# Conditioning weights as moving operand in four column groups, selector products for columns and gates, all first loads issued at once

## Chip, cores and metric

One Trainium2 chip, all 8 cores. Each core computes one of the 8 batch items; nothing passes between cores. The metric is the device time of the slowest core in microseconds.

## What is computed

A backbone of 4 layers over 2,048 latent and 256 context tokens of width 1,024. Each layer is modulated by a conditioning vector (one for the item, one for all context tokens), mixes tokens, and ends in a gated residual and a layer norm. Layers 0 and 2 mix by gated linear attention (GLA) in both directions, layers 1 and 3 by a two-dimensional neighbourhood attention (NA). The part that the change is about:

```python
def adaln(cond, w, b):
    m = jax.nn.silu(cond) @ w + b
    return jnp.split(m, 3, axis=-1)
...
    for i in range(DEPTH):
        sh_l, sc_l, gt_l = adaln(cond_lat, ada_w[i], ada_b[i])
        sh_c, sc_c, gt_c = adaln(cond_ctx, ada_w[i], ada_b[i])
        h_lat = x * (1 + sc_l) + sh_l
        h_ctx = ctx * (1 + sc_c) + sh_c
        ...
        x = layer_norm(ALPHA * x + gt_l * y_lat, ln_g[i], ln_b[i])
```

So a layer needs a product of two vectors of 1,024 with a matrix of 1,024 x 3,072: shift, scale and gate. It is the same for all tokens.

## The kernel before

Bass, one instruction stream for each engine, with semaphores written out by hand. A core's 2,304 tokens are 18 tiles of 128.

**Conditioning units.** A layer's 3,072 columns are 24 slices of 128. For each slice (`ada`, 1,024 x 128 floats, 512 KB, rows of 512 bytes) the unit `col(g)` (line 465) makes 8 f32 products, one per 128 rows: the weights are the stationary operand, the two conditioning vectors (`ccs`) the moving one, with two columns. The result, 128 values by 2, lies across the partitions; VectorE adds the bias (line 1011) and writes `mcol`. Each f32 product is two records in the trace. Slices 0 to 15 are shift and scale and are needed across the partitions, since the token tiles are transposed when they are modulated (`to_hT`). Slices 16 to 23 are the gate, needed as a row on every partition (`gtb`) where the output product is scaled. That is `gate` (lines 474, 784 and 1034): VectorE writes the 128 values onto a diagonal (`gdiag`), TensorE multiplies it by ones, ScalarE copies the result, in four parts of four products.

**Order.** The units of layer 0's shift and scale stand at the start (line 762). All others are spread over the layer before: `jobs` lists for layer l its own 8 gate slices, the 4 gate parts, and the next layer's 16 slices. In GLA (line 619) two jobs stand at the end of each of the iterations from 0 on; in NA one job stands in the third and fourth of each four token tiles (`na_ring`), each head pair having 18 tiles (16 in the last layer). SP loads slice g+2 when slice g has been multiplied (line 1493), into two buffers.

**The start.** SP loads the constants and 11 of the x tiles (512 KB each); ScalarE issues the small vectors and 9 of layer 0's 16 slices, then makes the sigmoid of the conditioning vector, then issues the rest as buffers come free; POOL issues the first GLA layer's weights. TensorE multiplies 16 slices, then transposes x in 9 pairs of tiles (line 492), which ScalarE and VectorE modulate into `hT`. The first layer's first product is line 538.

**The stages.** GLA: 25 steps over 4 heads and 5 groups of tiles, the two directions of neighbouring heads in one pass; attention line 571, transposes 576, state 585, cumulative sums 566, projections 546 and 553. NA: 8 head pairs; scores line 709 (two heads in the two row halves of the array), projections 641 and 649, weighted sums 724, exponentials on ScalarE (line 948), a DMA transpose of them on SP. After each mixer the output product, line 753, then norm and store.

## Time and profile before

| | us |
|---|---|
| median of two timed runs | 3326.41 (3312.2 to 3340.63) |
| the profiled execution | 3216.6 |
| its span (slowest core; others from 3189.0) | 3214.7 |
| TensorE busy | 2337.4 (73%) |
| VectorE busy | 1725.2 (54%) |
| ScalarE busy | 1499.8 (47%) |
| POOL busy | 1075.4 (33%) |
| stages on that core: start | 0 to 150 |
| GLA layer 0, output product | 150 to 705, to 816 |
| NA layer 1, output product | 816 to 1600, to 1725 |
| GLA layer 2, output product | 1725 to 2280, to 2415 |
| NA layer 3, output product | 2415 to 3105, to 3214.7 |

A page of the profile gives one execution on its slowest core. PE is TensorE, PEld its weight loads, DVE VectorE, ACT ScalarE, SP the engine that issues DMAs; a q behind a name is its sequencer, which waits or issues. The granted clock is a share of 2.4 GHz.

### The profile page before, as it was taken

What the parts mean: (1) busy time and instruction counts of PE and PEld (TensorE: products, weight loads), DVE (VectorE), ACT (ScalarE), POOL (GpSimd) and SP (SyncE); (2) the same over time, 40 slices, a digit from 0 to 9 for tenths busy, and PEclk for the clock granted to TensorE, in tenths of its full rate; (3) what the DMA queues carried; (4) which work ended last, traced back from release to release, by engine and by line L of the source; (5) the groups of instructions that cost most, each with busy time, mean ns of one, the idle gap of its engine ahead of it and who ended that gap; (6) DMA issues with size and microseconds to landing.
All of it is one profiled execution on the core that took longest, in us unless ns stands there. A gap on an engine that the chain in (4) does not pass through costs nothing.

```text
span 3214.7 us, 62367 instructions; the slowest of 8 cores (3189.0 to 3214.7 us)
## 1 busy us (share of the span) xinstructions
PE 2337.4 (73%) x20272; PEld 1701.9 (53%) x20272; DVE 1725.2 (54%) x3835; ACT 1499.8 (47%) x3162; POOL 1075.4 (33%) x871
## 2 busy tenths in 40 slices
PE   2886888777587776667576778887776777676665
PEld 2765777654365554445343557766544554444432
DVE  0244545659355445555584444456692455565557
ACT  0334545664345344555444345467542355555543
POOL 1033545668400111110075335455672111111019
PEclk9987888989788778888698778798886788888877
DMA  8242423135586888876745414231445878888774
GB/s 184 87 96 62 87 73 75 28 74 168 92 140 118 138 131 122 121 117 115 141 145 120 108 51 86 71 68 21 101 158 88 132 115 125 120 124 125 129 129 170
DMA packets 725116, 350.01 MB, mean 109 GB/s; under 512 B 563840, under 2 KB 678848, under 8 KB 724800
## 3 DMA queue, kind: packets, MB, share of 16 engines
q1 hardware_dynamic: 599056, 299.60, 43.5%
q0 software_dynamic: 108672, 37.96, 11.0%
q10 hardware_dynamic: 17072, 8.48, 1.0%
q8 instruction: 169, 2.77, 0.4%
q14 instruction: 147, 1.20, 0.1%
HBM read 215.06 MB, written 36.70 MB: 78 GB/s over the span
## 4 chain that ended last, share of the span: by engine, by line
PE 38%; DVE 17%; issue 13%; DMA 9%; POOL 9%; ACT 6%; SPq 3%; ACTq 2%; DVEq 1%; POOLq 0%
PE psum L471 6%; PE psum L649 6%; DMA arena<-arena 5%; PE psum L641 5%; PE psum L546 5%; SPq L1545 3%; DVE t L1240 3%; PE psum L553 3%; POOL arena L1449 3%; PE psum L724 2%; PE psum L566 2%; DVE xt L1280 2%; PE psum L709 2%; DVE t L1245 2%; DMA arena<-natab 2%
## 5 line engine op out<-in xcount | busy, mean ns | idle before, releaser
L948 ACT ACTIVATE arena<-t,nm 128x832 bf16<-128x832 f32 (+1 forms) x544 | 512.7, 943 | 594.4 <-DVE nm L1249 300.4
L1240 DVE CUSTOM_DVE_ANT_0 t<-psum,arena 128x832 f32<-128x832 f32 x416 | 391.9, 976 | 131.8 <-PE psum L709 118.8
L709 PE MATMUL psum<-arena,UT 64*128 64x256 bf16 (+4 forms) x1536 | 156.7, 310 | 283.7 <-DVE nm L1249 222.9
L1435 POOL DMA_DIRECT2D arena<-na_w_in x64 | 57.1, 901 | 816.8 <-PE psum L649 816.8
L724 PE MATMUL psum<-arena 128*128 128x64 bf16 (+1 forms) x3520 | 230.9, 203 | 127.2 <-DMA arena<-arena 126.4
L649 PE MATMUL psum<-arena,hT 128*128 128x128 bf16 x4480 | 313.1, 235 | 0.0
L641 PE MATMUL psum<-hT,arena 128*128 128x512 bf16 (+1 forms) x1216 | 291.7, 391 | 23.2 <-DMA arena<-na_w_in 23.2
L553 PE MATMUL psum<-arena,hT 128*128 128x256 bf16 x2304 | 292.3, 287 | 16.6 <-DVE lnb L1094 16.0
L649 PEld LDWEIGHTS psum<-arena,hT 128*128 128x128 bf16 x4480 | 288.4, 107 | 16.3 <-issue 7.7
L753 PE MATMUL psum<-arena,UT 128*128 128x512 bf16 x1120 | 268.6, 400 | 37.5 <-DVE t L1277 22.5
L724 PEld LDWEIGHTS psum<-arena 128*128 128x128 bf16 (+1 forms) x3520 | 182.7, 102 | 209.1 <-issue 153.0
L1245 DVE CUSTOM_DVE_ANT_0 t<-psum,arena 128x256 f32<-128x256 f32 (+7 forms) x288 | 135.1, 511 | 268.6 <-POOL arena L1449 233.0
L553 PEld LDWEIGHTS psum<-arena,hT 128*128 128x128 bf16 x2304 | 231.5, 102 | 61.8 <-issue 22.4
L471 PE MATMUL psum<-ccs,adaW 128*128 128x2 f32 x1344 | 200.1, 282 | 70.4 <-DVE ccs L1302 62.3
L709 PEld LDWEIGHTS psum<-arena,UT 64*128 64x128 bf16 x1536 | 64.5, 100 | 337.4 <-issue 308.4
L471 PEld LDWEIGHTS psum<-ccs,adaW 128*128 128x128 f32 x1344 | 197.6, 235 | 71.8 <-issue 70.7
L1477 POOL TENSOR_TENSOR arena<-arena,lnb 128x1024 f32<-128x1024 f32 x70 | 171.2, 2445 | 141.2 <-ACT arena L984 141.0
L1449 POOL TENSOR_SCALAR arena<-arena 128x1280 f32<-128x1280 f32 x32 | 109.7, 3439 | 319.7 <-DMA arena<-natab 319.7
L753 PEld LDWEIGHTS psum<-arena,UT 128*128 128x128 bf16 x1120 | 113.5, 103 | 184.4 <-issue 73.0
L1479 POOL TENSOR_TENSOR arena<-arena,lnb 128x1024 f32<-128x1024 f32 x70 | 193.2, 2760 | 10.0
L641 PEld LDWEIGHTS psum<-hT,arena 128*128 128x128 bf16 x1216 | 116.1, 104 | 150.8 <-issue 40.4
L546 PE MATMUL psum<-hT,arena 128*128 128x512 bf16 (+1 forms) x640 | 183.0, 448 | 17.7 <-DMA arena<-gla_w_in 14.2
(130 smaller groups left out, 4174.8 us busy)
## 6 DMA issues: line engine op xcount, KB each, us to landing
adaW<-ada_w SPq DMA_DIRECT2D x80, 512.0 KB, 4.5
xs<-arena SPq DMA_DIRECT2D x54, 512.0 KB, 2.9
arena<-natab SPq DMA_DIRECT2D x32, 640.0 KB, 5.4
xt<-xs SPq DMA_DIRECT2D x35, 512.0 KB, 4.2
lnb<-rope SPq DMA_DIRECT2D x32, 512.0 KB, 5.3
xt<-xt SPq DMA_DIRECT2D x128, 128.0 KB, 2.3
arena<-na_w_in POOLq DMA_DIRECT2D x64, 256.0 KB, 6.6
arena<-xin SPq DMA_DIRECT2D x22, 512.0 KB, 5.7
```

Source lines behind the costliest of these rows:

```text
L471: ins = e.matmul(pa[:, 2 * j:2 * j + 2], lhsT=ada_buf(g)[:, k, :], rhs=ccs[:, k, :], start=k == 0, stop=k == KC - 1)
L546: ins = e.matmul(pb[:, 0:n], lhsT=Wqk[:, k, j * 128:(j + 1) * 128], rhs=hT[:, k, a:a + n], start=k == 0, stop=k == KC - 1)
L553: ins = e.matmul(pb[:, i * 256:(i + 1) * 256], lhsT=hT[:, k, tk(t)], rhs=W[:, k, :], start=k == 0, stop=k == KC - 1)
L641: ins = e.matmul(ps_u[:, 0:n], lhsT=Wp[:, 4 * (p % 2) + w, k, :], rhs=hT[:, k, a:a + n], start=k == 0, stop=k == KC - 1)
L649: ins = e.matmul(ps_u[:, i * 128:(i + 1) * 128], lhsT=hT[:, k, tk(t)], rhs=Wp[:, 4 * (p % 2) + w, k, :], start=k == 0, stop=k == KC - 1)
L709: ins = e.matmul(S[hp][:, c0:c0 + m], lhsT=UT[hs, p, tk(t)], rhs=KT[hs, p % 2, key:key + m], start=True, stop=True)
L724: ins = e.matmul(ps[6][:, o:o + 64], lhsT=PT[0:m, 3 * hp + (n - 1) % 3, c * 128:(c + 1) * 128], rhs=V[0:m, (p % 2) * NT + v, hp * 64:hp * ...
L753: ins = e.matmul(ps[2 * (ti % 2) + nh][:, :], lhsT=UT[:, k, tk(t)], rhs=wout[k][:, nh * 512:(nh + 1) * 512], start=k == 0, stop=k == KC - 1)
L948: e.activation(out=E[:, 2 * hp + (n + 1) % 2, 0:cols], in_=Sx[:, hp, 0:cols], func=AF.Exp, scale=-1.0, bias=nm[:, (n + 1) % T, hp:hp + 1], ...
L1240: e.tensor_tensor_reduce(out=Sx[:, hp, c0:c0 + m], in0=S[hp][:, c0:c0 + m], in1=tab[:, 2 * (p % 2) + hp, tc:tc + m], scale=1.0, scalar=3.0 ...
L1245: e.tensor_tensor_reduce(out=Sx[:, hp, c0:c0 + m], in0=S[hp][:, c0:c0 + m], in1=tab[:, 2 * (p % 2) + hp, tc:tc + m], scale=1.0, scalar=3.0 ...
L1449: e.tensor_scalar(out=tab[:, 2 * (p % 2) + hp, :], in0=tab[:, 2 * (p % 2) + hp, :], scalar1=-1.0, scalar2=None, op0=ALU.mult).then_inc(*g_ ...
```

## The change

A slice becomes two units. `row(g)`: the conditioning vectors, widened with zeros to 32 columns (`ccp`), are the stationary operand, and the slice itself the moving one, 128 columns. The 8 products go to four groups of 32 output partitions in turn, two products summed in each. ScalarE copies the 128x128 result to `arow`; rows 0 and 1 of each group of 32 hold partial sums of the two conditionings. `col(g)` then sums the four groups by one product: for shift and scale `arow` is the weights and a selector of two columns the moving operand; for the gate two selectors, each with 128 equal columns, are the weights, so that the sum comes out on all partitions, and VectorE adds it to `gtb`, which SP has filled with the gate's bias at the layer's head (`gate_bias`). `gate` and `gdiag` go. A layer's jobs are then 24 rows and 24 columns, the column of a slice one job behind the next slice's row.

At the start all 16 slices have buffers, and 17 of the 18 x tiles (in the space of buffers that aren't used yet). SP issues the even slices and the constants, then x; ScalarE the odd slices; POOL's loads wait until the last two slices have landed. SP's loads of layer 0 wait for the last transpose.

```diff
-    cst = np.concatenate([np.eye(128), C_in, C_ex, s <= t, s > t, np.ones((128, 128))], 1).astype(np.float32)
+    sel = [s % 32 == c for c in range(2)]
+    cst = np.concatenate([np.eye(128), C_in, C_ex, s <= t, s > t] + [np.broadcast_to(c, (128, 128)) for c in sel] + sel, 1).astype(np.float32)
...
-    gdiag = sb("gdiag", [128, 4, 128], F32)
+    ccp = sb("ccp", [128, KC, 32], F32)
+    arow = sb("arow", [128, 2, 128], F32)
...
-    x0 = [XR[:, i, :] for i in range(9)] + [xt[:, 0, :], xt[:, 1, :]]
     off[0] = adaI0
-    adaI = carve(F32, 7, KC, 128)
-    ada0 = [adaW[:, 0, :, :], adaW[:, 1, :, :]] + [adaI[:, i, :, :] for i in range(7)]
+    adaI = carve(F32, 14, KC, 128)
+    XP = carve(F32, 2, D)
+    XU = UT[:, :, :].rearrange("p k t -> p (k t)").bitcast(F32)[:, 0:9 * D].rearrange("p (a b) -> p a b", a=9)
+    x0 = [XU[:, i, :] for i in range(9)] + [a[:, i, :] for a in (xt, lnb, XP) for i in range(2)] + [t1[:, i, 0:D] for i in range(2)]
+    ada0 = [adaW[:, 0, :, :], adaW[:, 1, :, :]] + [adaI[:, i, :, :] for i in range(14)]
...
-        todo = [("col", first + k) for k in range(8)]
-        todo += [("gate", 2 * cond + half) for cond in range(2) for half in range(2)]
+        cols = [first + k for k in range(8)]
         if l + 1 < DEPTH:
             first = len(ada_cols)
             ada_cols += [(l + 1, j) for j in range(16)]
-            todo += [("col", first + k) for k in range(16)] + [("sc1", l + 1)]
+            cols += [first + k for k in range(16)]
+        todo = []
+        for i, g in enumerate(cols):
+            todo += [("row", g)] + ([("col", cols[i - 1])] if i else [])
+        todo += [("col", cols[-1])] + ([("sc1", l + 1)] if l + 1 < DEPTH else [])
         jobs.append(todo)
-
+    gate_col = lambda l: [g for g, (l_, j) in enumerate(ada_cols) if l_ == l and j == 23][0]
+
+    first_units = [("row", 0)] + [u for g in range(1, 16) for u in (("row", g), ("col", g - 1))] + [("col", 15)]
...
-    ada_slot = lambda g: g % 9 if g < 16 else g % 2
+    ada_slot = lambda g: g if g < 16 else g % 2
...
-        def col(g, pa):
-            l, j = ada_cols[g]
+        def row(g, pa):
+
             pe.wait_ge(d_ada[ada_slot(g)], g)
             pe.wait_ge(v_cond, 2)
             for k in range(KC):
-                ins = e.matmul(pa[:, 2 * j:2 * j + 2], lhsT=ada_buf(g)[:, k, :], rhs=ccs[:, k, :], start=k == 0, stop=k == KC - 1)
-            ins.then_inc(*p_col(g))
-
-        def gate(l, part, pa):
-            if part:
-                pe.wait_ge(a_gate, l, part - 1)
-            else:
-                pe.wait_ge(v_col, jobs[l][7][1])
-            for jj in range(4):
-                pe.wait_ge(v_gd, l, part, jj)
-                e.matmul(pa[:, jj * 128:(jj + 1) * 128], lhsT=onesf, rhs=gdiag[:, jj, :], start=True,
-                         stop=True).then_inc(*p_gate(l, part, jj))
+                c = 32 * (k % 4)
+                ins = e.matmul(pa[c:c + 32, 0:128], lhsT=ccp[:, k, :], rhs=ada_buf(g)[:, k, :], start=k < 4, stop=k >= 4)
+            ins.then_inc(*p_row(g))
+
+        def col(g, pa):
+
+            l, j = ada_cols[g]
+            pe.wait_ge(a_row, g)
+            if j < 16:
+                e.matmul(pa[:, 0:2], lhsT=arow[:, g % 2, :], rhs=selc, start=True, stop=True).then_inc(*p_col(g))
+            else:
+                for c in range(2):
+                    ins = e.matmul(pa[:, c * 128:(c + 1) * 128], lhsT=selb[c], rhs=arow[:, g % 2, :], start=True, stop=True)
+                ins.then_inc(*p_col(g))
...
         pe.wait_ge(d_cst, 0)
-        for g in range(16):
-            if g >= 8:
-                pe.wait_ge(v_col, g - 8)
-            col(g, ps[g % 8])
+        for i, (kind, g) in enumerate(first_units):
+            if i >= 8:
+                pe.wait_ge(*((a_row if first_units[i - 8][0] == "row" else v_col), first_units[i - 8][1]))
+            (row if kind == "row" else col)(g, ps[i % 8])
...
-        def gate(l, part, pa):
-            cond, half = part // 2, part % 2
-            act.wait_ge(p_gate, l, part, 3)
-            e.activation(out=gtb[:, cond, half * 512:(half + 1) * 512], in_=pa, func=AF.Copy).then_inc(*a_gate(l, part))
+        def row(g, pa):
+
+            act.wait_ge(p_row, g)
+            if g >= 2:
+                act.wait_ge(p_col, g - 2)
+            e.activation(out=arow[:, g % 2, :], in_=pa[:, 0:128], func=AF.Copy).then_inc(*a_row(g))
...
-        for g in range(16):
-            if g == 9:
-                act.wait_ge(d_ccs, 0)
-                e.activation(out=cct[:, :, :], in_=ccs[:, :, :], func=AF.Exp, scale=-1.0).then_inc(*a_cond(0))
-            if g >= 9:
-                act.wait_ge(p_col, g - 9)
+        for g in range(1, 16, 2):
             e.dma_start(out=ada_buf(g), in_=ada_w[0, :, g * 128:(g + 1) * 128].rearrange("(k p) c -> p k c", p=128)).then_inc(*d_ada[ada_slot(g)](g, by=16))
+        act.wait_ge(d_ccs, 0)
+        e.activation(out=cct[:, :, :], in_=ccs[:, :, :], func=AF.Exp, scale=-1.0).then_inc(*a_cond(0))
+        for i, (kind, g) in enumerate(first_units):
+            if kind == "row":
+                row(g, ps[i % 8])
...
+            if j >= 16:
+                dve.wait_ge(d_gb, l)
+                part = gtb[:, :, (j - 16) * 128:(j - 15) * 128]
+                return e.tensor_tensor(out=part, in0=pa[:, 0:256].rearrange("p (a b) -> p a b", a=2), in1=part, op=ALU.add).then_inc(*v_col(g))
             dve.wait_ge(d_adab, 0)
-            e.tensor_scalar(out=mcol[:, l % 2, j, :], in0=pa[:, 2 * j:2 * j + 2], scalar1=adab[:, l * 24 + j:l * 24 + j + 1],
+            e.tensor_scalar(out=mcol[:, l % 2, j, :], in0=pa[:, 0:2], scalar1=adab[:, l * 24 + j:l * 24 + j + 1],
                             scalar2=None, op0=ALU.add).then_inc(*v_col(g))
...
-        def gate(l, part):
-            cond, half = part // 2, part % 2
-            for jj in range(4):
-                j = half * 4 + jj
-                dve.wait_ge(v_col, jobs[l][7][1])
-                if part:
-                    dve.wait_ge(p_gate, l, part - 1, jj)
-                elif l:
-                    dve.wait_ge(p_gate, l - 1, 3, jj)
-                e.tensor_scalar(out=gdiag[:, jj, :], in0=ident, scalar1=mcol[:, l % 2, 16 + j, cond:cond + 1], scalar2=None,
-                                op0=ALU.mult).then_inc(*v_gd(l, part, jj))
...
-            dve.wait_ge(a_gate, l, 3)
+            dve.wait_ge(v_col, gate_col(l))
...
+        e.memset(ccp[:, :, :], 0.0).then_inc(*v_cond(3))
...
-        e.tensor_tensor(out=ccs[:, :, :], in0=ccs[:, :, :], in1=cct[:, :, :], op=ALU.mult).then_inc(*v_cond(2))
-        for g in range(16):
-            col(g, ps[g % 8])
+        dve.wait_ge(v_cond, 3)
+        e.tensor_tensor(out=ccp[:, :, 0:2], in0=ccs[:, :, :], in1=cct[:, :, :], op=ALU.mult).then_inc(*v_cond(2))
+        for i, (kind, g) in enumerate(first_units):
+            if kind == "col":
+                col(g, ps[i % 8])
...
+            else:
+                pool.wait_ge(d_ada[14], 14)
+                pool.wait_ge(d_ada[15], 15)
...
-                sp.wait_ge(p_col, g - 2)
+                sp.wait_ge(p_row, g - 2)
                 e.dma_start(out=ada_buf(g), in_=ada_w[l, :, j * 128:(j + 1) * 128].rearrange("(k p) c -> p k c", p=128)).then_inc(*d_ada[ada_slot(g)](g, by=16))
...
+            else:
+                sp.wait_ge(p_tr, -1, NQ - 1, 1)
+            gate_bias(l)
             e.dma_start(out=normg[:, :], in_=gla_ng[l // 2].partition_broadcast(128)).then_inc(*d_ng(l, by=16))
...
             sp.wait_ge(p_y, l - 1, NT - 1, 1)
+            gate_bias(l)
...
+        def gate_bias(l):
+
+            if l:
+                sp.wait_ge(v_y, l - 1, NT - 1, 1)
+            for c in range(2):
+                e.dma_start(out=gtb[:, c, :], in_=adabr[l, 2 * D:3 * D].partition_broadcast(128)).then_inc(*d_gb(l, by=16))
...
-        e.dma_start(out=cst[:, :], in_=cst_d).then_inc(*d_cst(0, by=16))
+        for g in range(0, 16, 2):
+            e.dma_start(out=ada_buf(g), in_=ada_w[0, :, g * 128:(g + 1) * 128].rearrange("(k p) c -> p k c", p=128)).then_inc(*d_ada[ada_slot(g)](g, by=16))
+            if g == 0:
+                e.dma_start(out=cst[:, :], in_=cst_d).then_inc(*d_cst(0, by=16))
         for t in range(NT):
-            if t >= 11:
-                sp.wait_ge(p_tr, -1, (t - 11) // 2, 1)
-            e.dma_start(out=x0[t % 11], in_=xin[tk(t), :]).then_inc(*d_xt[t % 11](-1, t, by=16))
+            if t >= len(x0):
+                sp.wait_ge(p_tr, -1, (t - len(x0)) // 2, 1)
+            e.dma_start(out=x0[t % len(x0)], in_=xin[tk(t), :]).then_inc(*d_xt[t % len(x0)](-1, t, by=16))
```

## Rows read from the trace of the kernel before

**Rows 1.** Stretches A:B (us): length, TensorE and weight-load busy, line 471 alone, clock, DMA
```profile
0.00:150.00 150.00, 54.75 (x256) 54.69 (x256) 1.00 0.59 145
150.00:705.00 555.00, 58.93 (x384) 58.92 (x384) 0.84 0.31 69
...
816.00:1600.00 784.00, 49.08 (x384) 47.18 (x384) 0.80 0.77 122
...
2415.00:3105.00 690.00, 18.90 (x128) 18.32 (x128) 0.81 0.79 120
```
**Rows 2.** Stretches, line 481 alone (the gate products), the same columns
```profile
150.00:705.00 555.00, 8.53 (x32) 7.20 (x32) 0.84 0.31 69
...
816.00:1600.00 784.00, 4.52 (x32) 3.87 (x32) 0.80 0.77 122
```
**Rows 3.** Two stretches of line 471 alone, at two granted clocks
```profile
367.09:370.61 3.52, 3.52 (x32) 3.43 (x31) 1.00 0.30 32
422.52:429.48 6.96, 6.96 (x32) 6.87 (x32) 0.50 0.26 77
```
**Rows 4.** The chain in order of time: start us, us, what
```profile
4.17 16.85 ACTq L997
...
62.32 54.76 PE psum L471 x256
...
123.87 1.08 PE psum L492 x8
...
149.75 7.94 PE psum L538 x40
...
406.36 3.57 PE psum L566 x32
...
827.74 10.79 DMA arena<-na_w_in
...
855.86 8.05 PE psum L649 x144
```
**Rows 5.** Stretches of the first GLA layer: PE, PEld, DVE, ACT, POOL busy, clock, DMA
```profile
240.50:370.50 130.00, 98.89 (x729) 78.29 (x729) 63.95 (x143) 62.19 (x138) 55.70 (x67) 0.82 0.28 65
370.50:519.00 148.50, 132.48 (x924) 109.69 (x925) 66.71 (x151) 74.20 (x166) 66.26 (x74) 0.78 0.33 76
519.00:624.00 105.00, 84.56 (x673) 64.91 (x674) 66.22 (x141) 65.81 (x153) 62.69 (x71) 0.91 0.26 59
```
**Rows 6.** Stretches of the two NA layers, head pairs with and without units
```profile
872.20:1270.80 398.60, 297.72 (x3242) 223.56 (x3242) 198.94 (x541) 180.29 (x372) 41.60 (x25) 0.81 0.81 130
1270.80:1519.50 248.70, 172.99 (x2124) 122.66 (x2124) 143.24 (x375) 133.40 (x276) 28.76 (x16) 0.85 0.76 116
2464.80:2649.30 184.50, 138.51 (x1484) 102.28 (x1484) 93.00 (x247) 85.53 (x166) 20.77 (x13) 0.81 0.76 121
2649.30:3030.90 381.60, 264.09 (x3350) 185.62 (x3350) 223.80 (x565) 205.94 (x406) 49.28 (x28) 0.85 0.82 123
```
**Rows 7.** DMA queues from 28 to 32 us: packets, MB, share of 16 engines
```profile
q10 hardware_dynamic: 1098, 0.56, 68.2%
q0 software_dynamic: 1100, 0.23, 61.7%
```
**Rows 8.** DMA queues from 56 to 60 us, ScalarE's queue
```profile
q10 hardware_dynamic: 1055, 0.53, 47.7%
```
**Rows 9.** DMA queues from 124 to 132 us, SP's queue
```profile
q1 hardware_dynamic: 644, 2.37, 90.4%
```
**Rows 10.** DMA queues from 0 to 62 us, POOL's queue
```profile
q0 software_dynamic: 6368, 1.67, 27.8%
```
**Rows 11.** Instructions in order of time, TensorE from 1112.0 us: start us, us
```profile
1111.85 0.59 PE L471 MATMUL psum<-ccs,adaW 128*128 128x2 f32 x4
1112.37 0.53 PE L709 MATMUL psum<-arena,UT 64*128 64x512 bf16 x6
```
**Rows 12.** Line 814's copies: duration ns min/median/max, first and last start
```profile
L814 ACT ACTIVATE UT<-psum x16: 377/384/385, 159.0 to 2091.5; 128x256 bf16<-128x256 f32 x16
```

More of the change, by code:

```diff
@@ L435, in build @@
     d_cst, d_ccs, d_adab, d_w1, d_w2, d_ng, d_wo = (sig("d_" + n) for n in ("cst", "ccs", "adab", "w1", "w2", "ng", "wo"))
-    d_ada = [sig("d_ada%d" % i) for i in range(9)]
-    d_xt = [sig("d_xt%d" % i) for i in range(11)]
+    d_ada = [sig("d_ada%d" % i) for i in range(16)]
+    d_xt = [sig("d_xt%d" % i) for i in range(17)]
     d_xst = [sig("d_xst%d" % i) for i in range(3)]
-    d_lnc = sig("d_lnc")
+    d_lnc, d_gb = sig("d_lnc"), sig("d_gb")
     d_ln = [sig("d_ln%d" % i) for i in range(2)]
@@ L524, in gla_free @@
                 pe.wait_ge(v_col, u[1])
-            elif kind == "gate":
-                pe.wait_ge(a_gate, l, u[1])
+            elif kind == "row":
+                pe.wait_ge(a_row, u[1])
         def gla_unit(l, u, pb):
@@ L531, in gla_unit @@
                 return col(u[1], pb)
-            if kind == "gate":
-                return gate(l, u[1], pb)
+            if kind == "row":
+                return row(u[1], pb)
             _, s, x, j = u
@@ L660, in na_unit @@
                 col(p, ps_u)
-            elif kind == "gate":
-                gate(l, p, ps_u)
+            elif kind == "row":
+                row(p, ps_u)
         def na_unit_free(l, unit):
@@ L678, in na_unit_free @@
                 pe.wait_ge(v_col, unit[1])
-            elif kind == "gate":
-                pe.wait_ge(a_gate, l, unit[1])
+            elif kind == "row":
+                pe.wait_ge(a_row, unit[1])
         def na(l):
@@ L856, in gla @@
                 for u in its[i]:
-                    if u[0] == "gate":
-                        gate(l, u[1], ps[bank[u]])
+                    if u[0] == "row":
+                        row(u[1], ps[bank[u]])
         def freed(l, s):
@@ L927, in na_unit @@
                              func=AF.Copy).then_inc(*a_u(l, *unit[1:]))
-            elif kind == "gate":
-                gate(l, unit[1], ps_u)
+            elif kind == "row":
+                row(unit[1], ps_u)
         def na(l):
@@ L1107, in gla @@
                         col(u[1], ps[bank[u]])
-                    elif u[0] == "gate":
-                        gate(l, u[1])
                     elif u[0] == "sc1":
@@ L1191, in na_unit @@
                 col(unit[1], ps_u)
-            elif kind == "gate":
-                gate(l, unit[1])
             elif kind == "sc1":
@@ L1519, in gla @@
                 for u in its[i]:
-                    if u[0] == "col":
+                    if u[0] == "row":
                         ada(u[1] + 2)
```

30 lines of the change are left out of this document (16 added, 14 removed).

## Prediction

> **What bounds the kernel now.** I read the chain that ended last by line first: the conditioning products (line 471) head it, though they yield only a few columns of results. Then that line alone, by stage: busy 55 us in the first 150 us, 59 in the first GLA layer (the second repeats it), 49 and 19 in the two NA layers [rows 1]. One unit is 8 f32 products, 16 records of 128x128 weights against 2 columns; the gate products (line 481) add 8.5 us a GLA layer and 4.5 a NA layer [rows 2].
>
> The clock decides what a unit costs. 32 records took 3.52 us in a stretch granted 1.00 (2.4 GHz) and 6.96 in one granted 0.50 (1.2 GHz) [rows 3]: 1.76 or 3.48 us a unit. The first stretch reads 1.00 [rows 1], but its 256 records took 54.76 us [rows 4], 214 ns each: it ran at 1.2 GHz whatever that row says. TensorE had been idle for 62 us before.
>
> Third, the start in order of time [rows 4]. ScalarE is held while issuing weight loads (one issue took 16.85 us), and its sigmoid stands behind them, so products begin at 62.32 us; 16 units follow, then 9 pairs of token tiles are transposed, and the first layer begins at 149.75. Loads, products and transposes stand one after another.
>
> Last, stretches with and without units, otherwise the same work. GLA, five iterations each, cut at the first attention product [rows 5]: 130.0 us with 6 units and the gate products, 148.5 with 10 units, 105.0 with none. The first and third run in one direction; the second runs in the other and forms a second set of cumulative sums, 36 products of two records at 112 ns (32 took 3.57 us [rows 4]), 8 us. So the units cost 25.0 and 148.5-8-105 = 35.5 us there; for the first 8 units I take their PE time, 14 us. Together 74.5 us a GLA layer for 67.4 us of PE (58.9+8.5): 1.1 us of span per us of PE. NA [rows 6]: four head pairs with units 398.6 us, three without 248.7, so 398.6-4x82.9 = 67 us for 53.6 of PE (49.1+4.5), 1.25 per us; in the last layer 184.5-2x76.3 = 32 us for 23.4, 1.36 per us.
>
> **The change, part by part.**
>
> *The start.* ScalarE now issues 8 of the 16 ada loads; SP gets 8, ahead of its x tiles; POOL's loads wait for the last two. Two queues of 512-byte packets run side by side. Alone, ScalarE's moved 0.53 MB in 4 us [rows 8]; beside POOL's it moved 0.56 MB while the other had as many packets [rows 7]. So a queue gets 1,050 to 1,100 packets in 4 us whether or not another runs: 512 KB per 3.8 us on each, eight loads in 31 us, with the constants, the lead-in and the latency 36 us. The Trainium skill ("DMA: Bandwidth & Descriptors", Issuing engines are not separate DMA queues) says against this that issuing from several engines saves only sequencer time, since all run on the same 16 engines; the rows disagree, as one such queue leaves half of the engines' time free (47.7% [rows 8]). By that rule the loads would take 16x3.8 = 61 us. ScalarE is free some loads before the last one lands, so products begin at 28 to 37 us instead of 62.3.
>
> Then x: 18 tiles of 512 KB. Alone SP's queue moved 2.37 MB in 8 us [rows 9], 1.8 us a tile; beside POOL's packets I take 2.0, so the last lands at 36+36+2 = 74 us and the layer starts at about 77. A pair was transposed in (149.75-117.1)/9 = 3.6 us [rows 4], less than two tiles' 4.0, so x sets the pace if the products are done by about 50 us. Gain 149.75-77 = 72 us. Bounds: 80 (x at 1.76 us, loads done at 33) and 43 (all ada loads one behind the other).
>
> POOL's loads start 35 us later. Their 6,368 packets [rows 10] get one turn for each of x's 320 per 4 us, some 3,000 by 74 us, then 1,100 in 4 us: in by 86 us. Line 538's weights are first among them, the query weights are wanted 8 us after 77. That covers it; without cover it costs some 5 us.
>
> *Row unit* (for a column unit): again 8 products and 16 records, now 128x32 weights and 128 moving columns, into four column groups, which no row of before has. From above: 16 records at the 112 ns of the full-width f32 product, 1.8 us; transposing records of 128 f32 columns are no shorter, 1.08 us for 8 [rows 4]. From below: four groups at once, a quarter, 0.45 us. Nearest is the pair of row groups in NA: six products of together 1,664 columns held 0.53 us [rows 11], where 144 products of 128 columns took 8.05 us [rows 4], so 1,664 one after another would be 0.73 us. Groups do overlap. But each f32 product is two records in one group; if records start in order, the second holds back the next group, so two run at once: 16x112/2 = 0.9 us, which I take. Changing the tile shape costs too: line 709 starts 0.07 us later behind four records of line 471 (4x0.11 us) than a fifth would [rows 11]; with the way back I take 0.2 us. Row: 1.1 us, ends 0.65 and 2.0.
>
> The Trainium skill ("TensorE: Matmul & The Clock Gate", Part 3: Packing small matmuls) says that a weight load overlaps running products only where the row group differs; these four share one. No run here shows it; by that rule the records go one by one.
>
> *Column product.* Two records for a modulation column, 0.22 us; four, 0.45 us, for a gate column. A layer of 24 columns: 24x1.1+16x0.22+8x0.45 = 33.5 us of PE. The gate's diagonals, broadcast products, copies and their waits go.
>
> *GLA*: 33.5x1.1 = 37 us instead of 74.5; 75 us gained in two layers (ends 99 and 28). Units now stand in every iteration; those without had PE idle a fifth of the time (84.6 of 105.0 us busy [rows 5]), which is cover; without it the factor 1.1 stands.
>
> *NA*: 33.5x1.25 = 42 instead of 67; last layer (8x1.1+8x0.45)x1.36 = 17 instead of 32. 40 us gained (ends 59 and 3).
>
> *ScalarE copies* of 128x128 f32, one a row: between nothing and the 0.38 us of 128x256 [rows 12]; 0.3. PE asks for the copy one unit later, so only ScalarE's own time counts, and that in NA alone, where exponentials fill its steps: 32 copies, half on the path, 5 us (0 to 10). VectorE's column additions replace as many small ones: nothing, covered by its idle time.
>
> *Gate bias.* SP issues 2x512 KB at the head of each layer, ahead of the rope or bias tables, which are wanted later than POOL's weights. In layer 0 it follows the last transpose and is not wanted for iterations. In the others its 16 packets per engine stand beside POOL's weights, on whose landing the layer starts (10.79 us [rows 4]); at the 180 ns per 4 KB packet that the x rate gives, 3 us each, three layers, 9 us (0 to 9).
>
> **Sum** on the profiled execution: 72+75+40-5-9 = 173 us; its span goes from 3214.7 to 3042 us, 3216.6 to 3044 with what lies around it. The two timed runs, median 3326, were 3.4% longer than that execution. Subtracted from them, 3153; scaled by 0.946, 3147. I forecast 3150 us.
>
> **Rivals.** 0.60 for the forecast, gains 144 to 238 us, 3085 to 3180.
>
> *Rows one record after another*, 2.0 us: products end at 64 us and the pairs need 32 more, start gain 53; GLA 28, NA 3, less 14: 70 us, 3256. For: each record loads its own weights. Against: row groups overlap. 0.17.
>
> *The two queues share one rate*: start gain 43, total 144, 3182. For: the second queue in the row was POOL's with smaller packets, not SP's. 0.10.
>
> *PE stays at 1.2 GHz in row units, though they overlap*: 2.8 us with the column product; start gain 45, layers nothing, less 14: 31 us, 3295. For: 55 us of two-column products never raised the clock. Against: 128-column transposes next in the chain went at 135 ns a record. 0.08.
>
> *Slower: rows neither overlap nor reach 2.4 GHz*. 16x223 ns and the switch, 3.8 us a row, in every layer. GLA: (24x3.8+16x0.43+8x0.9)x1.1 = 116, 41 us lost in each; NA 64 and 19 lost; start gain 23, less 14: 156 lost, 3480. In general the layers gain 248-29-94r us for a row of r us; with a start worth 40 all is lost from r = 2.6, and 2% from 3.3. 0.05.
>
> **How the numbers follow.** About 2%, 66 us, is what a measurement of this kernel can tell from no change. Faster: the forecast, the shared queues and half of the one-by-one case (70 us stands on the border), 0.60+0.10+0.09 = 0.79. Same: that case's other half and the slow clock, 0.16. Slower: 0.05. The range goes from the upper ends, 238 us, to the one-by-one case with the spread of the runs (14 us): 3085 to 3270. 0.87 of the chance lies in those cases; sizes missed in them take the rest.
>
> **What would show it.** ScalarE's sigmoid at 25 to 35 us; line 538's first product near 77; SP's and ScalarE's ada packets at about 1,050 per 4 us each; a row's 16 records within 0.9 us at 2.4 GHz; GLA stretches near 110 us in one direction and 118 in the other; NA head pairs of 88 to 90 us for six of eight. Wrong if a row's records stand 110 ns apart, if the first products run at 1.2 GHz, or if a layer's first product comes over 3 us later after its POOL loads.

## The result and the profile after

The changed kernel takes 3052.2 us (median of 11 runs) where the kernel before takes 3229.6 (10 runs). In some executions of either kernel part of the chip's cores have a lower granted clock and the time is some per cent longer, so ratios here and below compare the other executions alone: 0.9439, 95% interval 0.9407 to 0.9471, so the changed kernel is faster by 5.6%. The profiled execution went from 3216.6 us to 3052.2. The two timed runs shown ahead of the prediction (3312.2 and 3340.63 us) are the longest of the ten: of eight further runs of the kernel before, seven took 3212.4 to 3248.5.

Where the time went, stage by stage. A stage goes from the first product of its kind to the first of the next one. For each of these marks the median over the eight cores is taken, and a stage is the difference of two of them, in us. The low-rank product (line 538 before, 551 after) is a GLA layer's first. "Head" is a layer's output product up to the next layer's first projection or low-rank product.

| stage | before | after | gained | in the sum of the prediction |
|---|---|---|---|---|
| start, to the first low-rank product | 148.0 | 98.0 | 50.0 | 72 |
| GLA layer 0 | 556.9 | 521.0 | 35.9 | 37.5 |
| head of layer 1 | 134.2 | 141.5 | -7.3 | -3 |
| NA layer 1 | 767.1 | 714.7 | 52.4 | 25 |
| head of layer 2 | 134.1 | 137.2 | -3.1 | -3 |
| GLA layer 2 | 556.9 | 519.7 | 37.2 | 37.5 |
| head of layer 3 | 133.3 | 141.8 | -8.5 | -3 |
| NA layer 3 | 669.4 | 652.2 | 17.2 | 15 |
| last output product | 104.3 | 104.1 | 0.2 | 0 |
| ScalarE's copies, in the NA layers | | | | -5 |
| whole | 3204.2 | 3030.2 | 174.0 | 173 |

The sum meets the whole within 1 us, but its terms do not: the start gave 22 us less, the heads lost 10 more, NA layer 1 gave 27 more and the copies took nothing of the 5. That they cancel is luck.

The new row units alone by stage (line 483), slowest core: stretch, length, TensorE busy, clock, DMA share, GB/s. These lines answer to [rows 1], where the old products held 54.75, 58.93, 49.08 and 18.90 us.

```profile
0.00:98.00 98.00, 17.04 (x256) 1.00 0.91 221
98.00:628.00 530.00, 16.35 (x384) 0.88 0.34 75
770.00:1488.00 718.00, 15.46 (x384) 0.82 0.80 129
...
2286.00:2946.00 660.00, 5.82 (x128) 0.82 0.81 124
```

One such unit in layer 1, in order of time (start us, us, engine, line):

```profile
913.00 0.88 PE L737 MATMUL psum<-arena 128*128 128x64 bf16 x14
913.81 0.65 PE L483 MATMUL psum<-adaW,ccp 128*32 128x128 f32 x16
914.38 0.53 PE L722 MATMUL psum<-arena,UT 64*128 64x512 bf16 x6
```

From its start to that of the next product a row unit holds TensorE for 0.57 us, changes of tile shape and all. An old unit took 1.76 or 3.48 us [rows 3].

GLA layer 0, the same five-iteration stretches as [rows 5] (130.0, 148.5 and 105.0 us there): length, then busy time of PE, PEld, DVE, ACT and POOL, clock, DMA.

```profile
186.30:297.20 110.90, 86.14 (x703) 64.28 (x700) 59.94 (x129) 59.70 (x139) 55.40 (x68) 0.86 0.32 72
297.20:425.80 128.60, 99.92 (x856) 79.00 (x853) 64.25 (x146) 74.22 (x169) 66.15 (x75) 0.89 0.34 67
425.80:539.60 113.80, 89.74 (x767) 67.98 (x764) 65.07 (x144) 70.85 (x165) 64.39 (x72) 0.91 0.30 71
```

The third stretch had no units before and holds five rows and five columns now: 8.8 us longer.

NA layer 1, three of its eight head pairs, the same columns. They answer to [rows 6], where a pair with units took 99.6 us on average and one without 82.9:

```profile
803.90:894.90 91.00, 63.83 (x794) 44.23 (x794) 48.03 (x125) 46.12 (x97) 10.48 (x7) 0.86 0.88 137
981.00:1067.90 86.90, 63.52 (x782) 44.15 (x782) 48.55 (x129) 45.20 (x97) 10.37 (x7) 0.83 0.86 137
1325.30:1405.30 80.00, 56.99 (x708) 40.34 (x708) 48.24 (x129) 44.55 (x93) 7.79 (x4) 0.86 0.59 113
```

The first two have units, the third has none. Six pairs hold them now instead of four.

The chain in time on the slowest core (start us, us, what), answering to [rows 4]:

```profile
5.70 7.17 ACTq L1006
...
26.28 4.36 ACTq L1006
30.67 31.71 DMA arena<-ada_w
65.82 3.66 PE psum L505 x16
97.67 9.62 PE psum L551 x40
...
750.32 19.71 DMA arena<-na_w_in
...
1613.08 13.01 DMA arena<-gla_dec_w
...
2270.85 15.20 DMA arena<-na_w_in
```

Two things stand out. The last conditioning slice (line 1006, ScalarE's queue) took 31.71 us to land, at 62.4 us. And the wait for the first weights of layer 1, 10.79 us in [rows 4], is 19.71 now.

### The profile page after: what moved, and what is told of

The parts are those of the page before. It is cut to its first block, busy times and chain, and to the rows that moved or that the text cites. A ratio compares the mean times of both kernels' runs of the same rounds, so it can differ in the third digit from the quotient of the medians.

```text
span 3050.6 us, 62773 instructions; the slowest of 8 cores (3014.5 to 3050.6 us)
## 1 busy us (share of the span) xinstructions
PE 2163.3 (71%) x20400; PEld 1510.7 (50%) x20400; DVE 1695.6 (56%) x3772; ACT 1513.9 (50%) x3242; POOL 1076.2 (35%) x871
## 4 chain that ended last, share of the span: by engine, by line
PE 32%; DVE 19%; issue 14%; DMA 14%; POOL 10%; ACT 6%; SPq 3%; ACTq 1%; DVEq 1%; POOLq 0%
DMA arena<-arena 6%; PE psum L662 6%; PE psum L654 5%; PE psum L559 5%; PE psum L579 3%; DVE t L1242 3%; POOL arena L1457 3%; SPq L1557 3%; PE psum L737 3%; DVE xt L1282 2%; PE psum L722 2%; DMA arena<-natab 2%; DVE t L1247 2%; DVE bst L1285 2%; POOL arena L1485 2%
## 5 line engine op out<-in xcount | busy, mean ns | idle before, releaser
L654 PE MATMUL psum<-hT,arena 128*128 128x512 bf16 (+1 forms) x1216 | 284.0, 383 | 38.2 <-DMA arena<-na_w_in 38.2
L662 PE MATMUL psum<-arena,hT 128*128 128x128 bf16 x4480 | 305.5, 232 | 0.0
L559 PE MATMUL psum<-hT,arena 128*128 128x512 bf16 (+1 forms) x640 | 169.0, 422 | 32.4 <-DMA arena<-gla_w_in 22.4
L898 ACT ACTIVATE arena<-arena,Dm 128x256 bf16<-128x256 f32 x136 | 69.4, 512 | 202.0 <-DVE arena L1168 151.2
L1434 POOL TENSOR_SCALAR arena<-arena,Dm 128x256 bf16<-128x256 f32 x136 | 139.3, 1034 | 76.9 <-DVE arena L1168 49.3
```

Source lines behind the costliest of these rows:

```text
L559: ins = e.matmul(pb[:, 0:n], lhsT=Wqk[:, k, j * 128:(j + 1) * 128], rhs=hT[:, k, a:a + n], start=k == 0, stop=k == KC - 1)
L654: ins = e.matmul(ps_u[:, 0:n], lhsT=Wp[:, 4 * (p % 2) + w, k, :], rhs=hT[:, k, a:a + n], start=k == 0, stop=k == KC - 1)
L662: ins = e.matmul(ps_u[:, i * 128:(i + 1) * 128], lhsT=hT[:, k, tk(t)], rhs=Wp[:, 4 * (p % 2) + w, k, :], start=k == 0, stop=k == KC - 1)
```

## Experiments

Every kernel here starts from the changed one. Stage times are taken as in the table, from one profiled execution each. The unedited changed kernel, profiled a second time, gave stages up to 5.2 us off the table's (layer 1 709.5, start 96.9, the three heads 416.8 in sum against 420.5), so a smaller difference shows little by itself.

### The start: what holds it at 98 us

Two suspects. ScalarE's last slices land late: from 28 us on, SP issues x behind its slices. The queues in two stretches of 4 us (packets, MB, and the sum of the packets' times as a share of 16 engines): first 32 to 36 us, both still loading slices:

```profile
q1 hardware_dynamic: 951, 0.48, 54.6%
q10 hardware_dynamic: 858, 0.43, 37.0%
```

Then 52 to 56 us, x on SP's queue (q1), slices on ScalarE's (q10):

```profile
q1 hardware_dynamic: 314, 1.16, 83.1%
q10 hardware_dynamic: 264, 0.13, 14.1%
```

Packet for packet the queues take turns, but x's packets are 4 KB and the slices' 512 B: the slices fall from 0.43 MB in 4 us to 0.13. The Trainium skill ("DMA: Bandwidth & Descriptors", Queues, rings and completion order) says that each of the 16 engines goes round its queues a whole packet at a time; these rows agree. The other suspect is TensorE's wait for the sigmoid, the first line of its waits in the start (us, times, longest):

```profile
PE psum L483 <- DVE ccp L1306: 38.3, 1, 38.3
...
PE psum L483 <- DMA arena<-ada_w: 1.9, 1, 1.9
```

**x held back** until slices 13 and 15 have landed:

```diff
+        sp.wait_ge(d_ada[13], 13)
+        sp.wait_ge(d_ada[15], 15)
         for t in range(NT):
...
             e.dma_start(out=x0[t % len(x0)], in_=xin[tk(t), :])...
```

> The changed kernel, with SyncE's x loads held until slices 13 and 15 of the first conditioning weights have landed. Two causes could set the changed kernel's start, whose first low-rank product comes at 98 us (median of the cores): (A1) the last slices on ScalarE's queue landed at 48.8 and 62.4 us because x's transfers took turns with them; (A2) the row units begin only at 38.3 us, behind ScalarE's issues and its sigmoid, and take 1.53 us each, so that sixteen end at 62.8 us in any case. By A1 alone the slices land by about 44 us, the last row unit ends by 47 and the first low-rank product comes at 79 to 82. By A2 alone, or by both together, the slices land by about 44 us but the last row unit still ends at 61 to 63 us and the first low-rank product stays at 96 to 99. If neither holds (the loads are limited by memory) slice 15 still lands after 58 us.

All slices had landed by 40.3 us (62.8 in the changed kernel), so two queues did load 8.4 MB in 40 us. The last row unit still began at 57 to 60 us, and the start went from 98.0 to only 93.9: the row units, begun at 34 to 37 us, set it. Having the slices in time is worth 4 us at most, with x now landing at 80 to 90 us (73 to 79 in the changed kernel).

**Odd slices issued by GpSimd**, so that ScalarE is free for its sigmoid:

```diff
 # ScalarE
-        for g in range(1, 16, 2):
+        for g in range(1, 2):
             e.dma_start(out=ada_buf(g), in_=ada_w[0, ...])
 # GpSimd
+        for g in range(3, 16, 2):
+            e.dma_start(out=ada_buf(g), in_=ada_w[0, ...])
```

> The changed kernel, with slices 3 to 15 of the odd half of the first conditioning weights issued by GpSimd, so that ScalarE issues only slice 1 ahead of its sigmoid and the row units can begin as soon as the weights land; x is not held. By A2 alone (late row units set the start) the rows begin at about 10 to 15 us, follow the slices, and the first low-rank product comes at 79 to 84 us. By A1 alone or by both together, x still takes turns with the last odd slices, which land at 55 to 65 us, and the first low-rank product stays at 94 to 99.

84.9 us, with all slices in by 38.9: 9 us more than having them in time alone, since this edit brings both the slices and the row units forward. Late row units are the larger cause. But the units did not follow the slices from 10 us on. TensorE's waits in the start of this kernel:

```profile
PE psum L483 <- DMA adaW<-ada_w: 16.9, 1, 16.9
PE psum L483 <- DVE ccp L1306: 10.0, 1, 10.0
```

The sigmoid is ready at 10 us; the second row then waits 16.9 us for slice 1, alone on ScalarE's queue. Its queues from 16 to 20 us show why:

```profile
q0 software_dynamic: 266, 0.96, 79.3%
q10 hardware_dynamic: 265, 0.14, 11.7%
q1 hardware_dynamic: 264, 0.13, 11.0%
```

Equal packets again, but GpSimd's queue (q0) carries the same slices in packets of 4 KB: seven times the bytes of its neighbours.

**Both edits**, GpSimd's odd slices and x held:

> Both edits at once: odd slices 3 to 15 issued by GpSimd, and x held until slices 13 and 15 have landed. If A1 and A2 both hold, each hiding the other, this alone brings the start down: slices landed by about 44 us, last row unit by 47, the nine transpose steps of 3.2 us behind it, first low-rank product at 78 to 82 us (98 in the changed kernel). If either one alone is the cause, it gives the same as the run with that edit. If x, held back, becomes the bound (9.4 MB at the 220 to 320 GB/s that the changed kernel's x loads reached, from 44 us on), the first low-rank product comes at 80 to 92.

86.0 us, no better than without the hold. The second row again waited 16 us for slice 1; and on four of the cores x, held back, landed only at 81 to 82 us; three of them started last, at 88 us. GpSimd's slices, in packets as large as x's, gained nothing from the hold.

**Slices 2 to 15 on GpSimd's queue**, x held until slice 13:

```diff
 # SP: only slice 0;  ScalarE: only slice 1
 # GpSimd
+        for g in range(2, 16):
+            e.dma_start(out=ada_buf(g), in_=ada_w[0, ...])
```

> The changed kernel with slices 2 to 15 of the first conditioning weights issued by GpSimd, whose transfers of the same slices went in packets of 4 KB at 240 to 250 GB/s, against 512 B packets on SyncE's and ScalarE's queues, in the run with the odd slices on GpSimd; x is held until slice 13 has landed. There the row units began in earnest only at 28 us, when slice 1, starved on ScalarE's queue, had landed, and then took 1.53 us each. Theory: packets of one size in one queue land in order, one slice each 2.1 us from about 6 us on, the row units follow them, the last ends at 38 to 42 us, and the nine transpose steps or x itself (9.4 MB at 300 GB/s from 33 us on) bring the first low-rank product at 68 to 75 us (84.9 with the odd slices alone on GpSimd). Rival: the memory that eight cores share allows no more than 250 GB/s a core; then x lands at 72 to 76 and the first low-rank product comes at 76 to 82.

81.9 us, the rival's number but not its reason: all slices had landed at 36.5 us, but slice 1, on ScalarE's queue, only at 24.6, so the rows after the first began at 25 us and their 1.53 us steps set the end. The last version (below) puts slice 1 in the same queue.

### The heads of the layers: the gate bias

```diff
 # SP, NA layer (GLA likewise: at i == -1)
             sp.wait_ge(p_y, l - 1, NT - 1, 1)
-            gate_bias(l)
...
+                    if n == 0:
+                        gate_bias(l)
                     for unit in extra.get(n, []):
```

> The changed kernel, with the two gate bias loads of each layer moved from the layer's head to a later place on SyncE's queue: in a neighborhood layer behind the first token tile's transposes, in a linear-attention layer behind its second iteration. Theory: the heads of layers 1, 2 and 3 (first output product to the first projection or low-rank product: 141.5, 137.2 and 141.8 us, before the change 134.2, 134.1 and 133.3) are longer because this load shares the DMA with GpSimd's first weights; then they fall to 134 to 136, 134 to 135 and 133 to 136, some 17 us in sum, and the layers themselves stay within 2 us. Rival: something else in the head is later (the gate's last column, the stores of x); then the three heads stay at 140 to 143, 136 to 138 and 140 to 143. Second rival: the load costs the same wherever it stands; then the layers grow by 5 to 9 us each.

The heads took 134.3, 132.1 and 133.5 us, in sum 20.6 less than in the changed kernel and 1.7 less than before the change; the four layers took 523.1, 709.2, 518.9 and 652.7 us. The waits of [rows 4]'s kind in its chain (slowest core):

```profile
744.43 11.30 DMA arena<-na_w_in
...
1592.76 9.90 DMA arena<-gla_dec_w
...
2247.28 9.38 DMA arena<-na_w_in
```

So the bias loads cost some 20 us at the heads (17 against the second profile of the changed kernel) and next to nothing elsewhere.

### The units in the layers

**One column group** for all eight products:

```diff
-                c = 32 * (k % 4)
-                ins = e.matmul(pa[c:c + 32, 0:128], ..., start=k < 4, stop=k >= 4)
+                ins = e.matmul(pa[0:32, 0:128], ..., start=k == 0, stop=k == KC - 1)
```

> The changed kernel with all eight products of a row unit in one column group (output partitions 0 to 31 only, one accumulation), and the ScalarE copy of those 32 rows alone. In the changed kernel the sixteen records of a unit start four at a time, 6 to 7 ns apart, the next four some 95 ns later (195 ns in the start). Theory: the four column groups work side by side, and that is what makes the unit short; then the sixteen records follow one another, first to last start 1.4 to 1.5 us instead of 0.37 (about 3 instead of 0.66 in the start), layer 1's pairs with units go from 85 to 86 us to 89 to 92, the layer from 715 to 735 to 750, each linear-attention layer from 520 to 530 to 545, and the start from 98 to 125 to 135 us. Rival: the order of the operands alone makes it short, the groups add nothing; then a unit stays under 0.5 us in the layers and every stage stays within 3 us.

The unit in layer 1 (core 2), with the product after it:

```profile
926.77 1.93 PE L482 MATMUL psum<-adaW,ccp 128*32 128x128 f32 x16
928.63 0.53 PE L721 MATMUL psum<-arena,UT 64*128 64x512 bf16 x6
```

It holds TensorE for 1.86 us against 0.57, so the column groups do work side by side. Layer 1 grew by 18.5 us (733.2), layer 3 by 8 (661.7 against 653.6, cores 0 to 3, since cores 4 and 5 had the clock at half throughout that layer). 24 units of 1.29 us more are 31 us of TensorE: a microsecond of it cost 0.6 us in layer 1. The GLA layers did not grow, against the expectation. The eight cores' median of the first, 528.1 us, holds four cores whose clock stood at half for 353 us of it and more; the other four took 512 to 522 (511 to 530 in the changed kernel). The second took 509 to 514 on all cores (516 to 528). On these cores the clock was at half for 72 to 95 us of a GLA layer, where in the changed kernel it was for 101 to 135: more work for TensorE went with a higher clock there. That the clock alone made up for the longer units is not shown.

The start went to 105.3 and not to 125, as nearly all units there ran at the higher clock too. The records of the row units there (slowest core; duration ns min/median/max, first and last start) were in this kernel

```profile
L482 PE MATMUL psum<-arena,ccp x224: 272/273/297, 42.0 to 72.0; 128*32 128x128 f32 x112
```

and in the changed kernel

```profile
L483 PE MATMUL psum<-arena,ccp x224: 394/418/422, 40.7 to 63.2; 128*32 128x128 f32 x112
```

In the one-group run the records first follow one another 213 ns apart, then 109, as in [rows 3] at half clock (217) and at full (110); in the changed kernel the next four come after 213. So in one group, each unit keeping TensorE busy longer, the clock had risen from 1.2 to 2.4 GHz by 42 us, and on all eight cores by the third unit. In four groups it stayed at 1.2 GHz to the end of the units on six cores; on cores 1 and 5 eight of the sixteen units ran at 2.4 GHz, and their start was no shorter for it (98.1 and 96.8), as the last slice landed at 61.5 to 62.8 us there too.

**The old order of operands** for the 16 column slices of a layer, everything else as changed:

```diff
+            if ada_cols[g][1] < 16:
+                for k in range(KC):
+                    ins = e.matmul(pa[:, 0:2], lhsT=ada_buf(g)[:, k, :], rhs=ccp[:, k, 0:2], start=k == 0, stop=k == KC - 1)
+                return ins.then_inc(*p_row(g))
...
-                e.matmul(pa[:, 0:2], lhsT=arow[:, g % 2, :], rhs=selc, ...)
+                e.matmul(pa[:, 0:2], lhsT=ident, rhs=arow[:, g % 2, 0:2], ...)
...
```

> The changed kernel with the column slices (16 of a layer's 24 units, all 16 of the start) computed in the old order of operands again: the weight slice stationary, two moving columns, eight products accumulated; the copy takes two columns, and the column product multiplies by the identity. The eight gate slices keep the new form, loads and queues are as changed. Theory: in layer 1 the old products cost twice, by their own time (3.5 us at full clock, 7.0 at half) and by the clock, which is granted at half speed for 29 to 43 us of each of its four pairs with units before the change and for 22 to 28 us of each pair after it; then pairs 3 to 6, which hold the sixteen units, go from 85 to 86 us to 98 to 108, with half speed for 30 to 43 us of each, and the layer from 715 to 765 to 800; each linear-attention layer goes from 520 to 540 to 560, layer 3 stays at 650 to 654, and the start goes from 98 to 165 to 195 us. Rival: layer 1's gain came from the gate units and the even spread over six pairs; then its pairs stay under 90 us and the layer under 730.

Start 129.7, GLA layers 539.6 (537 without cores 6 and 7, whose clock was at half for most of it) and 533.1, layer 1 733.5, layer 3 650.1. The expectation took the 32 records of [rows 3] for one unit; they are two. With 1.76 and 3.48 us a unit the start comes out right (16 steps of 3.84 us), but layer 1 grew by 19 us only, short of the expectation and just past its rival: pairs 3 to 6 took 89.6 to 90.9 us. So the old form was not all of layer 1's cost. The next two runs take the other difference: where the units stand.

**Units two to a slot in the NA layers** (the kernel before had one; but its unit was a whole column, where the changed kernel alternates rows and columns):

```diff
-                elif i % 4 >= 2 and ada:
-                    ex.append(ada.pop(0))
+                elif i % 4 >= 2:
+                    for _ in range(2):
+                        if ada:
+                            ex.append(ada.pop(0))
```

> The changed kernel with the units of the neighborhood layers set two to a slot, so that layer 1's 49 stand in its first three or four head pairs (as in the kernel before, which had one unit a slot there) instead of six. Theory: the new units are so short that their density costs nothing; pairs 1 to 3, with 8 row and 8 column units each, take 92, 87 to 89 and 87 to 89 us (90.7, 85.7 and 86.2 in the changed kernel), pairs 4 to 6 fall to 80 to 84, and layer 1 stays at 711 to 719 us. Rival: it was the spread over six pairs that brought layer 1 its gain beyond what the prediction gave; then pairs 1 to 3 go to 95 to 105 us and the layer to 730 to 745.

Layer 1 took 728.6 us: the theory fell, and the rival's 730 was just missed. Pairs 2 and 3, and pair 5 without units, on the slowest core (columns as for the pairs above):

```profile
910.50:1007.20 96.70, 65.28 (x848) 46.75 (x854) 49.55 (x133) 45.77 (x100) 10.37 (x7) 0.85 0.84 145
1007.20:1102.60 95.40, 65.09 (x832) 47.45 (x838) 49.38 (x134) 45.60 (x99) 10.40 (x7) 0.84 0.81 142
1185.10:1266.30 81.20, 56.31 (x703) 40.61 (x708) 47.83 (x125) 44.45 (x93) 10.37 (x7) 0.86 0.73 121
```

Even short units cost more close together: the same ones spread over six pairs save 14 to 19 us. None of that is TensorE's own work: over pairs 1 to 7 (sums of the eight cores' medians) it is busy for 429 us here and 431 in the changed kernel. It waits longer: 67 us against 59 for DMA, 113 against 104 for the other engines. Its waits for DMA in two pairs of this run (2 and 3), and in two of the changed kernel's with units (3 and 4; us, times, longest), slowest core each:

```profile
PE psum L739 <- DMA arena<-arena: 32.4, 17, 11.3
```

```profile
PE psum L737 <- DMA arena<-arena: 19.1, 12, 4.8
```

These are waits for the transposed exponentials. SP issues these transposes and the slices' loads alike; whether the loads, now closer together, hold the transposes up stays open, as no run moved the one without the other.

**The same with the old order of operands:**

> The run with the old order of operands for the column slices, with its units set two to a slot as well, so that old products stand as close as in the kernel before: one column in each slot of pairs 2 and 3. (There one such unit is 16 records, 1.76 us at full clock; the 3.5 us that the expectation of the run with one unit a slot took was that of two.) Theory: close together, old products lower the granted clock for the work around them, which is what the prediction's factor of span per PE time did not hold; pairs 2 and 3 go to 98 to 106 us with half clock for 33 to 45 us of each, and layer 1 to 740 to 760 (733.5 with one unit a slot). Rival: an old unit costs the same anywhere, some 1.2 to 1.7 us; then pairs 2 and 3 take 93 to 97 us and the layer stays at 730 to 738.

Pairs 2 and 3 on the slowest core, the same columns:

```profile
945.60:1055.80 110.20, 84.33 (x854) 63.23 (x854) 49.40 (x133) 46.04 (x101) 10.41 (x7) 0.78 0.73 127
1055.80:1164.40 108.60, 80.45 (x838) 59.81 (x838) 49.40 (x134) 45.77 (x100) 10.39 (x7) 0.77 0.68 125
```

Layer 1: 751.2 us, as expected. Medians of pairs 2 and 3: 104.0 and 104.4 us, with the clock at half for 39 and 44 us of them (22 and 25 in the changed kernel). Here the cost is TensorE's own: it is busy for some 80 us of each (65 and 66 with row units at the same places), and its wait for DMA is 9 us. Old products close together go with a lower clock for the work around them: 0.77 and 0.78 here, 0.84 and 0.85 with row units at the same places. So it was in the kernel before, whose four pairs with units average 99.6 us at 0.81 [rows 6].

**Two more ScalarE copies** per row unit:

```diff
+            for c in range(2):
+                e.activation(out=arow2[:, 2 * (g % 2) + c, :], in_=pa[:, 0:128], func=AF.Copy)
             e.activation(out=arow[:, g % 2, :], in_=pa[:, 0:128], func=AF.Copy)
```

> The changed kernel with two more ScalarE copies of each row unit's result into a spare tile (0.28 us each, so 0.56 us more of ScalarE per unit). If ScalarE's copies lie on the path in the neighborhood layers, layer 1 (24 units) grows by 10 to 14 us from 715 and layer 3 (8 units) by 4 to 5 from 652. If they are hidden, both stay within 2 to 3 us. The linear-attention layers stay within 3 us either way, and the start grows by 0 to 5.

Layer 1 took 713.1 us and layer 3 652.1, against 714.7 and 652.2, where copies on the path were expected to add 10 to 14 and 4 to 5: they are hidden.

### Both findings applied

All sixteen first slices on GpSimd's queue (slices 0 and 1 with semaphores of their own), x held until slice 12 has landed, the gate bias behind the heads; the changed kernel unedited in the same rounds.

> The changed kernel with both findings applied: all sixteen slices of the first conditioning weights issued by GpSimd, in one queue, x held until slice 12 has landed, and the gate bias loads moved behind the heads. Theory: slices land in order, one each 2 us from about 6 us on (14 of them did so in the run before, at 265 to 335 GB/s); the row units, no longer waiting for a starved slice 1 until 25 us, end at 36 to 40 us, and the first low-rank product comes at 66 to 72 us (98 in the changed kernel, 81.9 with fourteen slices on GpSimd); the three heads take 134, 133 and 134 us. In sum 28 and 20 us less than the changed kernel: 0.980 to 0.987 of its time in the same rounds. If the start is bound by x (two tiles each 3.4 us from 30 us on) the first low-rank product comes at 72 to 76. If gains at the start or at the heads are given back later, the ratio to the changed kernel stays above 0.99.

> The changed kernel once more, unedited, timed in the same rounds as the version with both findings applied, so that the two can be compared on one chip: 0.941 to 0.947 of the kernel before, first low-rank product at 97 to 99 us, layer 1 at 712 to 717 us.

The version takes 0.9337 of the time of the kernel before (0.9322 to 0.9352), the changed kernel again 0.9439 (0.9425 to 0.9454). The runs compared do not meet: at most 3004.3 us against at least 3030.3; their medians, 2998.6 and 3032.9, stand at 0.989, a smaller gain than the 0.980 to 0.987 expected. The heads took 135.6, 132.7 and 133.1 us. The start took 74.6, not 66 to 72. Its queue from 16 to 20 us:

```profile
q0 software_dynamic: 344, 1.26, 105.4%
```

and TensorE's waits:

```profile
PE psum L484 <- DMA adaW<-ada_w: 11.3, 2, 9.5
PE psum L506 <- ACT hT L976: 6.7, 8, 0.9
PE psum L506 <- DVE sc L1037: 4.8, 1, 4.8
```

One queue with 4 KB packets moved 1.26 MB in 4 us, and all slices had landed by 35.8 us. The row units end near 37; then TensorE waits 4.8 us for VectorE's scales, and nine steps of 3.2 us follow at the pace of the copies out of PSUM, with x landing just ahead (67 to 70 us on seven cores; 73 on the eighth, whose start took 79.3). Loads, scales and copies still stand one behind the other.

## Why the prediction was right and wrong

**The base, the step that failed.** The prediction's sum gives 3216.6 - 173 = 3044 us for the profiled execution; it measured 3052.2. The ratio it scaled by, 0.946, lies in the measured interval. Then it set the gain on the two timed runs ("Subtracted from them, 3153; scaled by 0.946, 3147. I forecast 3150 us."). With eight further runs the median is 3229.6, 97 us lower, and so 3052.2 lies below the range, whose low end of 3085 was worked out from the same base. From 3229.6 the same gain would have given 3057. It had said that the two runs were 3.4% longer than the profiled execution, and asked no further which was the normal one.

**The start (72 taken, 50 measured).** Two queues side by side were right: 951 and 858 packets in 4 us (1,050 to 1,100 taken), and all slices in by 40.3 us once x is held. By the rule of the Trainium skill ("DMA: Bandwidth & Descriptors", Issuing engines are not separate DMA queues), as the prediction worked it out, the loads would have taken 61 us; these rows disagree. What failed is "x sets the pace if the products are done by about 50 us": x had landed at 73 to 79 us, near the 74 taken, but the transposes behind the products began only at 64 to 70. The products began at 35 to 38 us, behind ScalarE's eight issues; they ran at 1.2 GHz on six of the cores, 1.53 us a step, 24.5 us for sixteen; and x's large packets held the last slices to 62.8 us. Holding x alone gave back 4 us, freeing ScalarE alone 13, both 12, and all slices in order in one queue 23. The prediction counted turns by the packet for POOL's small packets beside x, but not for ScalarE's slices.

**The row unit (1.1 us taken, 0.57 measured).** The prediction let two column groups run at once; all four do. The one-group run gives 1.86 us for the same records, and the sixteen records start in fours, 6 to 7 ns apart within a four. From the rule of the Trainium skill ("TensorE: Matmul & The Clock Gate", Part 3: Packing small matmuls) that weight loads overlap running products only across row groups, the prediction worked out for one of its rivals that the records would go one by one; here, in one row group and four column groups, they overlap, and the weight loads of a four start 7 ns apart as well.

**NA layer 1 (25 taken, 52 measured).** Two errors of one sign. The smaller unit gives 24 x 0.53 x 1.25 = 16 us more, 41 in all; with the units about as dense as before, 767.1 - 728.6 = 38 was measured. The rest, 14 to 19 us, is the spread over six pairs: the prediction multiplied TensorE's time by the factor of the dense units, 1.25, where the one-group run gives 0.6 for spread ones. Pairs with units took 85 to 91 us, not 88 to 90. Layer 3 gained 17 for 15.

**GLA (37.5 taken, 36 and 37 measured).** Right in size by luck, not by its working: by the measured unit the factor of 1.1 would have given 52 us, and in the one-group run more TensorE time in row form cost these layers nothing, at a higher clock. A microsecond of the old form does cost them: in the old order, where these units take 25 us more of TensorE, the layers lose 16 to 19 and 13 us. The stretches came to 110.9 us as forecast in one direction, and to 128.6 instead of 118 in the other.

**The heads (9 taken, 19 measured)** were right in cause, and the run with the bias moved shows it: 20.6 us. It was taken at half its size. **ScalarE's copies (5 taken)** cost nothing: tripled, they changed neither NA layer. **POOL's later loads** were covered, as forecast: the first low-rank product waited for VectorE's copies alone (2.4 us).

Of the rivals, rows one after another and one shared rate fell. Row units at 1.2 GHz came true in the start alone, and there on six of eight cores; for the start that rival gave a gain of 45 us, and 50 was measured.

## What to carry to other kernels

Work out the gain on the profiled execution, and where the timed runs stand per cents off it, ask which of them is the normal one before the forecast is set on either. Where two queues share the DMA engines, count packets, not bytes: a queue of 512 B packets keeps its turns but loses its rate as soon as a neighbour's packets are 4 KB, so put what is needed first ahead in one queue. A factor of span per TensorE microsecond holds for one form of product at one density, no further.

## What was not expected of the hardware

The same weight slices, issued by GpSimd, moved in packets of 4 KB and at 1.26 MB in 4 us from one queue, where SP's and ScalarE's queues moved 0.48 and 0.43 MB with 512 B packets side by side. Shorter work went with a lower clock of TensorE: the start's row units ran at 1.2 GHz to their end on six of eight cores in four groups, and at 2.4 GHz from the third unit on, on all eight, in one.
